# The end of a one-core encoder layer: tile 0 added before the last expert's copy, pairs read tile by tile, final products on GpSimd and ScalarE

### What is the reference?

```python
def rms_norm(x, g):
    xf = x.astype(jnp.float32)
    y = xf * lax.rsqrt(jnp.mean(xf * xf, axis=-1, keepdims=True) + EPS)
    return (y * g.astype(jnp.float32)).astype(x.dtype)
...
    for e in range(N_EXPERTS):
        he = jax.nn.silu(t @ w_gate[e]) * (t @ w_up[e])
        y = y + combine[:, e:e + 1] * (he @ w_down[e]).astype(f32)
...
        x = x + hier_moe(rms_norm(x, norm2_g[l]), moe_w_rg[l], moe_b_rg[l], moe_w_re[l], moe_b_re[l],
                         moe_w_gate[l], moe_w_up[l], moe_w_down[l])
    return rms_norm(x, final_norm_g)
```

### What was edited?

Tiles 1 and 2 of X are read back between the pairs, no longer ahead of all of them. Expert 31's copy moves from VectorE to ScalarE, where it stands ahead of the load of the activation table; VectorE makes both additions of tile 0 in its place. Tile 1's second row is no longer added by TensorE: ScalarE scales it and GpSimd adds it. TensorE does all `held_rows` ahead of the remaining diagonal products. The final product of tiles 0 to 2, one instruction of VectorE before, becomes a product with the gain on GpSimd (`weighted`) and a scaled copy on ScalarE (`scale_tile`); VectorE keeps tile 3's.

```diff
--- before.py
+++ after.py
@@ -505,6 +505,9 @@
         x_back = [sem(f"x_back{t}") for t in range(T - 1)]
         root_ready = sem("root_ready")
         out_ready = sem("out_ready")
+        last_ready = sem("last_ready")
+        weighted = sem("weighted")
+        second_scaled = sem("second_scaled")
         out_stored = sem("out_stored")
 
         def open_bank(key):
@@ -678,8 +681,7 @@
             load_down((NE - 1) % FIRST, NE - 1)
             sp.wait_ge(xe_full, NE)
             sp.wait_ge(y_full, NE - RING)
-            for t in range(T - 1):
-                sp.dma_start(X[:, t, :], x2_d[t * P:(t + 1) * P, :]).then_inc(x_back[t], 16)
+            sp.dma_start(X[:, 0, :], x2_d[0:P, :]).then_inc(x_back[0], 16)
 
             sp.wait_ge(nmax_ready, 1)
             with sp.If(sp.value_load(nmax[0:1, 0:1]) > BLOCK):
@@ -703,13 +705,15 @@
             for q in range(2):
                 sp.wait_ge(y_stored[q], 16 * (NE // 2 - 1))
             for t in range(T):
+                if 0 < t < T - 1:
+                    sp.dma_start(X[:, t, :], x2_d[t * P:(t + 1) * P, :]).then_inc(x_back[t], 16)
                 for r in range(2):
                     sp.dma_start(ypair[:, t, r], y_d[r * S + t * P:r * S + (t + 1) * P, :]).then_inc(pair_landed[t][r], 16)
             for t in range(T - 1):
                 sp.wait_ge(out_ready, t + 1)
                 sp.dma_start(out_v[:, t, :], X[:, t, :]).then_inc(out_stored, 16)
             for n in range(2):
-                sp.wait_ge(out_ready, T + n)
+                sp.wait_ge(last_ready, n + 1)
                 cols = slice(n * 512, (n + 1) * 512)
                 sp.dma_start(out_v[:, T - 1, cols], X[:, T - 1, cols]).then_inc(out_stored, 16)
             sp.wait_ge(out_stored, 16 * (T + 1))
@@ -1205,15 +1209,14 @@
                 rank_rows(t, 1, diag_w1[:, t], 0)
                 rank_rows(t, 1, diag_w1[:, t], 1).then_inc(sum_full, 1)
 
-            pe.wait_ge(diag_ready, T)
+            pe.wait_ge(diag_ready, T - 1)
             pe.wait_ge(y_ready, NE)
             held_rows(0, 1, False, True).then_inc(sum_full, 1)
-            held_rows(1, 1, False)
-            second_rows(1)
+            held_rows(1, 1, False, True).then_inc(sum_full, 1)
             held_rows(2, 0, True)
             held_rows(2, 1, False)
+            held_rows(T - 1, 1, False)
             second_rows(2)
-            held_rows(T - 1, 1, False)
             for n in range(2):
                 rank_rows(T - 1, 0, diag_w0, n, last=False)
             for n in range(2):
@@ -1432,6 +1435,9 @@
                     for i in range(2):
                         act.wait_ge(slots_full, i + 1)
                         act.activation(slots_held[i], banks[i][:, :], ACT.Copy).then_inc(slots_ready, 1)
+            act.wait_ge(y_full, NE)
+            act.wait_ge(y_stored[1], (NE // 2 - 1) * 16)
+            act.activation(Y[:, 1], banks[5][:, :], ACT.Copy).then_inc(y_ready, 1)
             act.wait_ge(nmax_ready, 1)
             with act.If(act.value_load(nmax[0:1, 0:1]) > BLOCK):
                 act.wait_ge(y_ready, NE)
@@ -1449,15 +1455,33 @@
                                accum_out=stat[:, 48 + T - 1:48 + T] if n == 0 else tail_sq).then_inc(squares_ready, 1)
                 act.wait_ge(squares_ready, SQ3 + T + n)
 
-            for t in range(T - 1):
+            def square_tile(t):
                 act.wait_ge(x3_ready, 2 * t + 2)
                 act.activation(sqj, X[:, t, :], ACT.Square, accum_out=stat[:, 48 + t:49 + t]).then_inc(squares_ready, 1)
                 act.wait_ge(squares_ready, SQ3 + t + 1)
-                if t == T - 2:
-                    square_sum(0)
+
+            def guess_tile(t):
                 root_guess(stat[:, 56 + t:57 + t], stat[:, 52 + t:53 + t])
+
+            def scale_tile(t):
+                act.wait_ge(weighted, t + 1)
+                act.wait_ge(root_ready, t + 1)
+                act.activation(X[:, t, :], ypair[:, t, 0], ACT.Copy, scale=stat[:, 56 + t:57 + t]).then_inc(out_ready, 1)
+
+            act.wait_ge(pair_landed[1][1], 16)
+            act.activation(ypair[:, 1, 1], ypair[:, 1, 1], ACT.Copy, scale=wts[:, 1, 1:2]).then_inc(second_scaled, 1)
+            square_tile(0)
+            guess_tile(0)
+            square_tile(1)
+            guess_tile(1)
+            scale_tile(0)
+            square_tile(2)
+            guess_tile(2)
+            scale_tile(1)
+            square_sum(0)
             square_sum(1)
-            root_guess(stat[:, 56 + T - 1:57 + T - 1], stat[:, 52 + T - 1:53 + T - 1])
+            guess_tile(T - 1)
+            scale_tile(2)
 
 
         @block.vector
@@ -1819,7 +1843,7 @@
                                       ALU.is_equal, ALU.mult).then_inc(onehot_ready, 1)
 
             def diagonals():
-                for t in range(1, T):
+                for t in range(2, T):
                     dve.tensor_scalar(diag_w1[:, t], ident[:, :], wts[:, t, 1:2], None, ALU.mult).then_inc(diag_ready, 1)
                 dve.tensor_scalar(diag_w0, ident[:, :], wts[:, T - 1, 0:1], None, ALU.mult).then_inc(diag_ready, 1)
 
@@ -1845,7 +1869,6 @@
                     scale_tokens(1)
                 elif e % 2 == 1 and (e + 3) // 2 < PAIRS:
                     scale_tokens((e + 3) // 2)
-            copy_y(NE - 1)
             dve.wait_ge(nmax_ready, 1)
             with dve.If(dve.value_load(nmax[0:1, 0:1]) > BLOCK):
                 with dve.Fori(0, NE * OVB) as n:
@@ -1876,11 +1899,6 @@
                 link(dve.scalar_tensor_tensor(tmp, tmp, -0.5, stat[:, 52 + t:53 + t], ALU.mult, ALU.mult))
                 dve.scalar_tensor_tensor(guess, tmp, 1.5, guess, ALU.add, ALU.mult).then_inc(root_ready, 1)
 
-            def finish(t):
-                dve.wait_ge(root_ready, t + 1)
-                dve.scalar_tensor_tensor(X[:, t, :], X[:, t, :], stat[:, 56 + t:57 + t], gfb,
-                                         ALU.mult, ALU.mult).then_inc(out_ready, 1)
-
             def add_first(t):
                 dve.wait_ge(x_back[t], 16)
                 dve.wait_ge(pair_landed[t][0], 16)
@@ -1889,46 +1907,41 @@
 
             def add_sum(t, n):
                 dve.wait_ge(first_added, t + 1)
+                if t < 2:
+                    dve.wait_ge(second_added, t + 1)
                 dve.wait_ge(sum_full, t + 1)
                 half = X[:, t, n * 512:(n + 1) * 512]
                 dve.tensor_tensor(half, banks[sum_bank(t)[n]][:, :], half, ALU.add).then_inc(x3_ready, 1)
 
-            def add_second(t):
-                dve.wait_ge(first_added, t + 1)
-                dve.wait_ge(pair_landed[t][1], 16)
-                dve.scalar_tensor_tensor(X[:, t, :], ypair[:, t, 1], wts[:, t, 1:2], X[:, t, :],
-                                         ALU.mult, ALU.add).then_inc(second_added, 1)
-
             add_first(0)
-            add_second(0)
+            dve.wait_ge(first_added, 1)
+            dve.wait_ge(pair_landed[0][1], 16)
+            dve.scalar_tensor_tensor(X[:, 0, :], ypair[:, 0, 1], wts[:, 0, 1:2], X[:, 0, :],
+                                     ALU.mult, ALU.add).then_inc(second_added, 1)
             add_first(1)
-            dve.wait_ge(second_added, 1)
             add_sum(0, 0)
             add_sum(0, 1)
-            add_first(2)
             add_sum(1, 0)
             mean_square(0)
             add_sum(1, 1)
-            dve.wait_ge(gf_landed, 16)
             root(0)
-            finish(0)
+            add_first(2)
+            mean_square(1)
+            root(1)
             add_sum(2, 0)
-            mean_square(1)
             add_sum(2, 1)
-            root(1)
-            finish(1)
             mean_square(2)
             root(2)
             dve.wait_ge(squares_ready, SQ3 + T + 1)
             link(dve.tensor_tensor(stat[:, 48 + T - 1:48 + T], stat[:, 48 + T - 1:48 + T], tail_sq, ALU.add))
             mean_square(T - 1)
-            finish(2)
             root(T - 1)
             dve.wait_ge(root_ready, T)
+            dve.wait_ge(gf_landed, 16)
             for n in range(2):
                 cols = slice(n * 512, (n + 1) * 512)
                 dve.scalar_tensor_tensor(X[:, T - 1, cols], banks[sum_bank(T - 1)[n]][:, :], stat[:, 56 + T - 1:56 + T],
-                                         gfb[:, cols], ALU.mult, ALU.mult).then_inc(out_ready, 1)
+                                         gfb[:, cols], ALU.mult, ALU.mult).then_inc(last_ready, 1)
 
 
         @block.gpsimd
@@ -2042,6 +2055,14 @@
                 pool.wait_ge(held_done, NE * OVB * 3 + 1)
                 pool.nop().then_inc(moe_done, 1)
 
+            pool.wait_ge(first_added, 2)
+            pool.wait_ge(second_scaled, 1)
+            pool.tensor_tensor(X[:, 1, :], ypair[:, 1, 1], X[:, 1, :], ALU.add).then_inc(second_added, 1)
+            pool.wait_ge(gf_landed, 16)
+            for t in range(T - 1):
+                pool.wait_ge(x3_ready, 2 * t + 2)
+                pool.tensor_tensor(ypair[:, t, 0], X[:, t, :], gfb, ALU.mult).then_inc(weighted, 1)
+
 
```

### What does the profiler show before the change?

The page is one execution under the profiler, slowest core; times in us unless marked ns, Lnnn a source line. Parts: engine busy times, 40 slices in busy tenths (PEclk is TensorE's granted clock), DMA queues, the critical chain, the costliest instruction groups (busy, mean ns, idle before and its releaser), DMA issues.

```text
span 524.1 us, 7686 instructions
## 1 busy us (share of the span) xinstructions
PE 494.1 (94%) x2924; PEld 267.5 (51%) x2924; DVE 212.9 (41%) x565; ACT 137.1 (26%) x357; POOL 75.1 (14%) x101
## 2 busy tenths in 40 slices
PE   5999999999999999999999999999999996979894
PEld 4446544557765555445446555555555543544331
DVE  2317320576676670116763422222223322242167
ACT  3404211354376761203131111111111111112023
POOL 1000000362100000000213122222222222111000
PEclk9999999999999999999999999999999999899998
DMA  8996000010099003941079999999999999999974
GB/s 298 359 272 259 2 1 0 16 36 3 27 392 416 9 1 149 425 148 41 2 284 372 420 418 418 418 420 418 419 418 418 419 418 420 422 418 420 406 315 161
DMA packets 36038, 139.95 MB, mean 267 GB/s; under 512 B 9848, under 2 KB 12984, under 8 KB 23712
## 3 DMA queue, kind: packets, MB, share of 16 engines
q1 hardware_dynamic: 30656, 131.38, 63.1%
q0 software_dynamic: 4816, 7.85, 4.0%
q10 hardware_dynamic: 528, 0.22, 0.2%
HBM read 130.47 MB, written 16.39 MB: 280 GB/s over the span
## 4 chain that ended last, share of the span: by engine, by line
PE 72%; DMA 17%; DVE 5%; SPq 2%; issue 1%; ACT 1%; DVEq 0%; ACTq 0%; POOLq 0%
PE bank L1065 15%; PE bank L747 12%; DMA EW<-in_moe_w_up 11%; PE bank L933 9%; PE bank L1078 7%; PE bank L906 5%; PE bank L976 3%; PE bank L965 3%; DMA EW<-y_scratch 2%; PE bank L1038 2%; DMA EW<-in_w_in 2%; PE bank L755 1%; PE bank L853 1%; PE bank L739 1%; DMA y_scratch<-G,sidx 1%; PE bank L1201 1%
## 5 line engine op out<-in xcount | busy, mean ns | idle before, releaser
L1065 PE MATMUL bank<-EW,WO 128*64 128x256 f32 x640 | 76.9, 391 | 8.4 <-DMA EW<-in_moe_w_up 6.7
L747 PE MATMUL bank<-EW,XT 128*128 128x512 f32 (+1 forms) x192 | 64.1, 495 | 0.0
L1065 PEld LDWEIGHTS bank<-EW,WO 128*64 128x64 f32 x640 | 44.2, 134 | 35.8 <-DMA EW<-in_moe_w_up 9.2
L933 PE MATMUL bank<-WO,XT 128*128 128x512 f32 x128 | 56.6, 595 | 0.0
L1411 ACT ACTIVATE G<-bank 128x128 f32<-128x128 f32 x32 | 8.9, 278 | 177.1 <-PE bank L1065 177.1
L1778 DVE TENSOR_TENSOR G<-G,bank 128x128 f32<-128x128 f32 x32 | 9.2, 288 | 111.3 <-ACT G L1411 111.3
L2002 POOL DMA_INDIRECT y_scratch<-G,sidx x30 | 30.2, 1008 | 157.7 <-DVE G L1791 146.5
L747 PEld LDWEIGHTS bank<-EW,XT 128*128 128x128 f32 x192 | 32.9, 190 | 31.0 <-issue 31.0
L1791 DVE COPY G<-bank 128x512 f32<-128x512 f32 x32 | 22.1, 692 | 45.7 <-PE bank L1078 45.7
L1078 PE MATMUL bank<-EW,G 128*64 128x512 f32 x160 | 38.2, 598 | 0.0
L933 PEld LDWEIGHTS bank<-WO,XT 128*128 128x128 f32 x128 | 23.7, 190 | 27.3 <-issue 27.3
(11 more groups left out here) (295 smaller groups left out, 644.7 us busy)
## 6 DMA issues: line engine op xcount, KB each, us to landing
EW<-in_moe_w_gate SPq DMA_DIRECT2D x20, 1024.0 KB, 20.8
EW<-in_moe_w_up SPq DMA_DIRECT2D x20, 1024.0 KB, 24.4
EW<-in_moe_w_down SPq DMA_DIRECT2D x20, 1024.0 KB, 26.8
y_scratch<-MIX SPq DMA_DIRECT2D x8, 512.0 KB, 9.1
WO<-in_w_out SPq DMA_DIRECT2D x2, 2048.0 KB, 12.1
MIX<-in_moe_w_gate SPq DMA_DIRECT2D x4, 1024.0 KB, 22.1
MIX<-in_moe_w_up SPq DMA_DIRECT2D x4, 1024.0 KB, 24.6
WO<-in_moe_w_gate SPq DMA_DIRECT2D x4, 1024.0 KB, 20.9
```

The lines of the kernel that those rows point to most:

```text
L747: mm = pe.matmul(ps[:, 0:width], xnT[:, c, t * P:(t + 1) * P], w_in_sb[:, c, col:col + width], start=(c == 0), stop=(c == C - 1))
L933: mm = pe.matmul(ps[:, :], xnT[:, c, t * P:(t + 1) * P], w_out_sb[:, c, n * 512:(n + 1) * 512], start=(c == 0), stop=(c == C - 1))
L1065: mm = pe.matmul(bank[BLOCK * m:BLOCK * (m + 1), 0:2 * P].rearrange("p (w n) -> p w n", w=2), xeT[:, c, par * BLOCK:(par + 1) * BLOCK], wv ...
```

### How fast was the old version?

| What | Value |
|---|---|
| median of 3 runs | 525.94 us (525.81 to 525.96) |
| profiled execution | 525.94 us, its span 524.1 us |
| TensorE busy over the span | 494.1 us (94%) |
| VectorE, ScalarE, GpSimd busy | 212.9, 137.1, 75.1 us |
| copy of expert 31 out of PSUM (VectorE, L1791) | starts 503.18, takes 0.69 us |
| first addition of tile 0 (VectorE, L1887) | starts 504.08, takes 1.28 us |
| both additions of tile 2's sums (VectorE, L1894) | 513.35 to 514.82 |
| last square of tile 3 begins (ScalarE, L1448) | 517.32 us |
| store of tile 2 issued, last store issued | 519.72, 521.63 us |

### What was predicted before the run?

ScalarE, no longer TensorE, was to set the end: 0.9 us for the later last product plus 0.3 for the stores made 1.2 us slower. Prediction: 527.2 us, between 525.2 and 528.6.

### What happened to the run time?

Change in run time: +0.7%.

| | before | after |
|---|---|---|
| median | 525.95 us (525.81 to 526.72, 4 runs) | 530.01 us (529.53 to 531.51, 4 runs) |
| ratio | | 1.007, 95% interval 1.0048 to 1.0092 |
| profiled execution, its span | 525.94 us, 524.1 us | 529.53 us, 527.7 us |
| GpSimd busy | 75.1 us | 84.5 us |

The change made the kernel slower by 4.1 us by the medians, where 1.2 us was forecast; 530.01 us lies above the forecast's range of 525.2 to 528.6. First the page of the kernel after: busy time, share and instructions of each engine.

What follows compares the result with a forecast made beforehand.

Steps and rivals of the forecast that it cites:

- tile 2's sums: Sums behind tile 2's addition and the 1.36 us to the refined root: start at 513.8 against 513.35, end at 515.2.
- the addition of tile 1's second row: GpSimd's addition after ScalarE scales the row: 2.35 us, ending at 509.05.
- Tile 0's root and tile 2's addition: VectorE work after tile 1's sums, forecast to end near 512.4.
- The stores: Tile 2's store leaves near 521.6, 1.9 later than before, right ahead of the last two; 0.3 us added.
- ScalarE's queue and the hand-overs: Chain up to the last product, with ScalarE setting the end: last product at 521.1 instead of 520.18, 0.9 us slower.
- tile 3's last half square: Behind tile 1's scaled copy (1.1) in ScalarE's queue, both half squares (1.4) done at 519.5, where before 518.0.
- the last root: After tile 3's half squares, variance, guess and root take 1.5 us more; then the last product starts at 521.1.
- tile 1's sums: VectorE's two sums of tile 1, after GpSimd's addition, forecast to end near 510.5.
- the table load: ScalarE loads its table only after copying expert 31 until about 503.9; ScalarE free at 505.5.
- ScalarE's scaling: Scaling tile 1's row on ScalarE after the table load: 1.06 us, ending at 506.6.
- no longer set the end: TensorE done near 514.7 instead of 517.0, not expected to set the end; ScalarE would.
- The way to tile 1's sums: Expert 31's copy until about 503.9, table load to 505.5, scaling to 506.6, GpSimd's addition to 509.05, sums near 510.5.

### Why was the prediction wrong?

**The main cause.** The change put a product of 128x1024 elements on GpSimd for each of tiles 0 to 2. GpSimd reads both inputs from SBUF, and while it did so, VectorE's instructions with two tensor inputs in SBUF stood still until the product ended. Two steps of tile 0's reciprocal root, 128x1 elements each, took 0.84 and 2.27 us instead of 0.15 and 0.16, and everything behind them on VectorE (tile 2's addition, tile 1's root, tile 2's sums) came that much later. The tail, from the copy of expert 31's transposed product on VectorE to the end of the span, grew by 3.9 us (23.86 to 27.74), and this is 2.9 of them: with the products left out the last product started 20.11 us after that copy, with them 22.97, before the change 19.94. With the products in place and only the short steps written with one tensor input it was 20.66 us, and the kernel took 527.66 us instead of 530.01.

The Trainium skill, "SBUF — State Buffer", section "Who interferes with whom", states the rule: a VectorE instruction with two SBUF inputs contends with a GpSimd instruction that reads SBUF, not with one that only writes it, because its second input comes through the read interface that the two engines share. The Trainium skill, "SBUF — State Buffer", section "Summary: rules for kernel authors", adds that the second of the two to issue is blocked until the first finishes. The traces agree: with one tensor input the steps took 0.21 us beside a running product; beside a fill that only writes they took 0.15 and 0.16; an addition with one input in a PSUM bank kept its 0.69 us; and the held step ended with the product, 510.93 against some 510.9 us. One row is less sharp: in the kernel with one-input steps, tile 2's addition began 0.2 us before the running product should have ended by its row, and was not lengthened.

**The step that failed.** The prediction took every duration from a kernel in which GpSimd was idle at the end, and let VectorE go on at that speed beside GpSimd's products. It gave these products no term at all, neither their own 2.35 us each nor what they do to VectorE; of GpSimd's work it costed only the addition of tile 1's second row. Tile 0's root and tile 2's addition were to end near 512.4 us. They ended at 514.93 (514.65 in the trace), and with the products left out at 512.07. Both times are moved by the difference in when the copy of expert 31's transposed product started, so that they can be set beside the kernel before; so are those given as moved below. The products' own time was indeed off the path: the first two ended at 513.23 and ScalarE's scaled copies of tiles 0 and 1, which take their results, began at 515.15 and 518.91, and the third ended at 519.53, ahead of the copy of tile 2 at 522.15. What they cost was paid by VectorE, 2.86 us.

**The stores.** The prediction saw that tile 2's store would now leave right ahead of the last two and added 0.3 us as a guess. It cost 0.9: from the start of the last product to the end 4.77 us instead of 3.92, and 3.89 again when tile 2's product alone was given back to VectorE, in a gap of 1.4 us where VectorE waited anyway, so that its store was issued 2.2 us earlier. The last two stores then landed 2.0 us after their issue, not 2.9. This term was mis-sized by a factor of three.

**ScalarE's queue and the hand-overs.** Net of what the change wins elsewhere, this was to be the main loss, 0.9 us. With the products left out and all the rest of the change in place, the last product started only 0.17 us later than before. The queue itself was real: behind tile 2's sums it put tile 3's last half square 1.07 us later than before (4.3 us behind these sums was forecast, 4.23 measured), and 0.60 us was won back because tile 2's product no longer stands ahead of the last root, as forecast. What was mis-sized is the way up to there: tile 2's sums were to end at 515.2 and ended at 514.52 (moved), so 0.3 us ahead of before and not 0.4 behind. Only 0.1 of these 0.7 us were there when tile 1's sums ended (510.40 moved, forecast 510.5), though the table load had ended 0.4 early: ScalarE's scaling took 1.15 us instead of 1.06, and GpSimd began 0.15 us behind it. The other 0.6 lay in the root, the addition and the sums behind that, which overlapped a little more than the prediction had them. (Two of its sums are 0.1 us off by themselves: 506.6 and 2.35 make 508.95, 519.5 and 1.5 make 521.0.) So the direction, slower, was right, but of the 3.9 us by which the tail grew the reason given for it carried 0.2 net. The time was above the forecast because of a loss that the forecast did not have.

**What was right.** TensorE ended near 514.2 us (514.7 forecast) and no longer set the end, and in the chain of waits the reads of the pairs let go at 503.64 instead of 506.46 us. The way to tile 1's sums ran as forecast: ScalarE's copy of expert 31, the table load, the scaling of tile 1's row and GpSimd's addition followed each other within 0.2 us each, and VectorE sat idle for 2.48 us until the addition was done. That path used up most of the 2.8 us by which the reads let go sooner: with the products left out, tile 2's sums ended only 0.3 us sooner than before the change. This is read from the timelines; whether tile 1's row would be added faster in another place was not tried. With both costs taken away (the products left out and tile 2's product on VectorE) the kernel took 526.05 us beside 526.4, no difference that can be told (0.9983 to 1.0014).

### What carries over to other kernels?

Before an elementwise operation goes to GpSimd, list what VectorE does in the same microseconds: each instruction with two tensor inputs in SBUF, however small, may wait for the whole of a GpSimd instruction that reads SBUF, and the loss shows on VectorE's chain, not on GpSimd. Here the steps on 128x1 elements could be written as tensor-by-scalar operations with one tensor input; that took 0.05 us more per step and won 2.3 us. And work that fills a gap of an engine which waits anyway can cost less than the same work on an idle engine: tile 2's product on VectorE took 1.28 us in such a gap and delayed nothing (22.88 us to the last product, not 22.97), and it let a store leave 2.2 us sooner, ahead of the last ones, which won 0.9.

### What did the runs show of the hardware?

- The time for which a VectorE instruction is held beside a GpSimd product lies inside its recorded duration: 2.27 us "busy" for a step of 0.16. Busy sums and idle columns hide it; the spread of one line's durations (159/160/2272 ns) shows it.
- It goes both ways. When the small steps no longer waited, VectorE's addition of 1.29 us ran between the products, and GpSimd's two products took 5.66 us instead of 4.66.
- Back-to-back GpSimd instructions can catch each step of a dependent chain anew: the first step was let go at 510.93, the next began at 510.97 and found the second product already running.
- A store of 512 KB right ahead of two of 256 KB held these up: they landed 2.9 us after their issue, and 2.0 us when the large one left 2.2 us sooner.
